# A hybrid decoder block on eight cores: the order of the long convolution's DRAM writes and reads on one DMA-issuing queue

### What is the reference?

```python
def mixer(xn, w_in, conv_a_w, conv_b_w, conv_b_bias, ln_b_gain, ln_b_bias, w_out):
    h = jnp.einsum("btd,de->bte", xn, w_in)
    b_gate, c_gate, h_a, glu_val, glu_gate = jnp.split(
        h, [W_A, 2 * W_A, 3 * W_A, 3 * W_A + W_B], axis=-1)
    y_a = b_gate * causal_depthwise_conv(c_gate * h_a, conv_a_w)
    g = glu_val * jax.nn.sigmoid(glu_gate)
    z = causal_depthwise_conv(g, conv_b_w) + conv_b_bias.astype(g.dtype)
    y_b = jax.nn.silu(layer_norm(z, ln_b_gain, ln_b_bias))
    y = jnp.concatenate([y_a, y_b], axis=-1)
    return jnp.einsum("bte,ed->btd", y, w_out)
# then: h += rms_norm(mix); ff = swiglu(rms_norm(h)); h += rms_norm(ff)
# D_MODEL 1024, SEQ 2048 a core, W_A = W_B = 512, D_FF 2816, 16 meta tokens
```

### Which lines change?

The four reads of unit m are issued in the same round as its write, behind the load of tile 8 + m, and wait for the landing of the write just issued; the next unit's write is issued behind them.

```diff
         for m in range(NU):
             write_g(m)
-            if m >= 1:
-                read_g(m - 1)
 
             if m < 8:
                 load_x(8 + m)
-        read_g(NU - 1)
+            read_g(m)
         sp.wait_ge(s_xn, NT + 1)
```

### What does the profiler show before the change?

One profiled execution on the slowest core, in us unless ns is written; L12 is line 12 of the kernel. 1 busy time (PEld: TensorE's weight loads), 2 busy tenths in 40 slices (PEclk: granted clock), 3 DMA queues, 4 the chain that ended last, 5 costly groups with the idle time before them and its releaser, 6 DMA issues.

```text
span 753.8 us, 11297 instructions; the slowest of 8 cores (748.2 to 753.8 us)
## 1 busy us (share of the span) xinstructions
PE 723.4 (96%) x3972; PEld 333.4 (44%) x3972; DVE 272.2 (36%) x451; ACT 233.0 (31%) x483; POOL 95.8 (13%) x171
## 2 busy tenths in 40 slices
PE   4988989999999999999999999999999999999995
PEld 2443434444444554444444444444444444444442
DVE  4246622356555883121212144443212121213333
ACT  5544623463335753111111142222111111112111
POOL 4300000001002323122211100000111111000000
PEclk9999999999999999999999999999999999999998
DMA  8997877145214999977765521112455545301111
GB/s 225 193 215 152 165 156 173 30 87 99 39 32 68 200 157 200 146 112 113 122 102 84 73 40 57 57 56 78 71 76 84 75 70 79 57 1 57 56 57 56
DMA packets 38536, 74.78 MB, mean 99 GB/s; under 512 B 4417, under 2 KB 14785, under 8 KB 38482
## 3 DMA queue, kind: packets, MB, share of 16 engines
q0 software_dynamic: 21600, 44.57, 37.7%
q1 hardware_dynamic: 16882, 29.50, 14.2%
HBM read 99.70 MB, written 10.53 MB: 146 GB/s over the span
## 4 chain that ended last, share of the span: by engine, by line
PE 87%; DMA 6%; ACT 2%; DVE 2%; issue 1%; SPq 1%; ACTq 0%; DVEq 0%
PE bank L351 55%; PE bank L581 20%; PE bank L538 7%; DMA sb_y<-x 3%; PE bank L415 2%; DMA gd<-sb_gt 1%; PE bank L507 1%; PE bank L358 1%; DMA sb_g4mem<-gd 1%; ACT sb_zb L613 1%; SPq L326 1%; ACT L619 1%; DVE sb_zb L795 1%; DVE sb_gt L821 0%; DVE sb_xnT L805 0%
## 5 line engine op out<-in xcount | busy, mean ns | idle before, releaser
L351 PE MATMUL bank<-sb_xn2T,sb_wr 128*128 128x512 bf16 x1408 | 304.2, 379 | 0.0
L351 PEld LDWEIGHTS bank<-sb_xn2T,sb_wr 128*128 128x128 bf16 x1408 | 137.8, 98 | 166.1
L581 PE MATMUL bank<-sb_w_down,sb_actb 128*128 128x512 bf16 x704 | 153.4, 379 | 0.0
L979 DVE TENSOR_TENSOR sb_actb<-bank,sb_sring 128x512 bf16<-128x512 f32 x88 | 60.8, 691 | 237.2 <-PE bank L351 236.4
L760 ACT ACTIVATE sb_sring<-bank 128x512 f32<-128x512 f32 x88 | 52.5, 597 | 243.2 <-PE bank L351 243.1
L581 PEld LDWEIGHTS bank<-sb_w_down,sb_actb 128*128 128x128 bf16 x704 | 68.6, 98 | 81.4
L351 PE MATMUL bank<-sb_xnT,sb_wr 128*128 128x512 bf16 (+1 forms) x448 | 87.6, 349 | 1.8 <-DVE sb_y L929 1.8
L351 PE MATMUL bank<-sb_xnT,sb_w_out 128*128 128x512 bf16 x256 | 60.9, 390 | 1.2 <-DVE sb_xnT L805 1.2
L351 PEld LDWEIGHTS bank<-sb_xnT,sb_wr 128*128 128x128 bf16 x448 | 38.6, 97 | 48.5 <-issue 5.0
L225 POOL DMA_DIRECT2D sb_wr<-w_gate x44 | 23.2, 528 | 279.7 <-PE bank L351 279.7
L538 PE MATMUL bank<-sb_w_out,sb_y 128*128 128x512 bf16 x256 | 56.9, 379 | 0.1
(11 more groups left out here) (92 smaller groups left out, 457.7 us busy)
## 6 DMA issues: line engine op xcount, KB each, us to landing
sb_wr<-w_gate POOLq DMA_DIRECT2D x44, 256.0 KB, 4.2
sb_wr<-w_up POOLq DMA_DIRECT2D x44, 256.0 KB, 4.7
sb_g4mem<-gd SPq DMA_DIRECT2D x64, 135.0 KB, 4.4
sb_y<-x SPq DMA_DIRECT2D x16, 512.0 KB, 8.1
sb_h<-x POOLq DMA_DIRECT2D x16, 512.0 KB, 7.3
out<-sb_h SPq DMA_DIRECT2D x16, 512.0 KB, 2.6
sb_w_down<-w_down POOLq DMA_DIRECT2D x22, 256.0 KB, 6.8
sb_wr<-w_in POOLq DMA_DIRECT2D x12, 256.0 KB, 5.3
```

The costliest lines, as they stand in the source:

```text
L351: mm = pe.matmul(bank[:, 0:ncol], w[:, k, :], src[:, k, col0:col0 + ncol], start=(k == 0), stop=(k == KD - 1))
L581: mm = pe.matmul(banks[bank_d(g) + dh][:, :], actb[:, f, j * 128:(j + 1) * 128], w_down[:, f, dh * 512:(dh + 1) * 512], start=(f == 0), st ...
L979: dve.tensor_tensor(out=actb[:, f, t2 * 512:(t2 + 1) * 512], in0=bank_u(n)[:, :], in1=sring[n % 2][:, :], op=ALU.mult).then_inc(s_act, 1)
```

### What were the times without the change?

| what | value |
|---|---|
| time, median of 3 runs | 758.0 us |
| profiled execution, its own time | 755.36 us |
| its span, slowest core (core 5) | 753.8 us |
| spans of the 8 cores | 748.2 to 753.8 us |
| TensorE busy | 723.4 us, 96% |
| VectorE, ScalarE, GpSimd busy | 272.2, 233.0, 95.8 us |
| issue to landing, median: 4 reads into `sb_g4mem`, 135 KB each | 4.4 us |
| issue to landing, median: input tile into `sb_y`, 512 KB | 8.1 us |

### What was expected?

TensorE (96% busy) was taken to bound the kernel; 8.5 us lost (3.5 + 3.5 for late tiles, 1 to 2 for new waits) against 7 won gave about +1.5 us, no change: 759.5 us, range 752 to 767.

### What happened to the run time?

The edit cost 1.1% of the run time.

The changed kernel takes 764.6 us against 755.8 us, medians of 6 runs each that were taken side by side: a ratio of 1.0106, with an interval of 1.0066 to 1.0146. The medians differ by 8.9 us, and the ratio alone would make it 8.0 us. The profiled execution took 763.64 us, and its slowest core (core 2) has a span of 762.0 us against 753.8 us.

What follows compares the result with a forecast made beforehand.

Steps and rivals of the forecast that it cites:

- The length of a round: SyncE's queue: own write's landing 4.78 us, then issuing four reads 1.93 us, about 6.8 us with gaps; TensorE's round 5.4 to 7.
- The gain: TensorE, stage of the 16 units: two waits for shifted copies and slow matmuls given back, 4.2 + 3.3 = 7.5 us; 7 taken.
- The price of the late tile loads: Input tile loads behind SyncE's longer rounds: load at 45.24 us and last at 73.3 us each late, some 3.5 us lost apiece.
- In the last four units ... the queue keeps up again: SyncE's queue, last four units: no tile loads, writes landing in 2 to 3 us, so it no longer falls behind.
- the term of 1 to 2 us for new short waits: Convolutions on TensorE whose copies now come barely in time: 1 to 2 us lost in new short waits.
- The strongest way to the other side: Queue behind every round; convolutions wait three or four times more, slow matmuls behind each: 768 us; slower by over 1%: 0.16.
- Taking 1.7 us off for each wait that goes: 32 matmuls behind each of two TensorE waits take 3.58 and 3.56 us, others 1.91; 3.3 us in all given back.

### Why was the prediction near on the time and far too low on the loss?

The prediction was 759.5 us, no change beyond 1%, with a range of 752 to 767; measured were 764.6 us against 755.8, slower by 1.06% (interval 0.66 to 1.46%). The time lies in the range, but the kernel lost 8 to 9 us where the sum had come to 1.5. The main cause: SyncE's queue issues in order, and the new order puts the landing of a write and the issuing of four reads one after the other ahead of the next write. Such a round, from one unit's write to the next unit's, took 6.9 us on average in the trace (16 writes from 28.10 to 131.87 us), while TensorE comes round every 5.4 us where nothing else holds it. The queue spent 60.2 us of the stage waiting for landings, against 6.3 us before. With the writes moved to ScalarE's queue and everything else left in the new order, the loss was gone (ratio 0.9993, interval 0.9975 to 1.0011). With the old order and a wait for the landing added behind the reads, nothing was lost (1.0002); with that wait ahead of the reads, the time was 1.5% longer (1.0152).

Point by point:

- The length of a round, predicted as 4.78 us of landing and 1.93 of issuing, about 6.8 us with gaps: right, 6.9 us.
- The gain, predicted as two waits of 2.0 and 2.2 us and the slow matmuls behind them, 7.5 us at most: the waits went as predicted, and TensorE stood 3.1 us ahead after the first. But the size was read from the slowest core. These two waits came to 4.2 us on that core and to 1.7 us in the mean of the 8 cores, and on no other core were the matmuls behind them slow, so that most cores had far less to win.
- The price of the late tile loads, predicted as 3.5 us twice: mis-sized. The first of the two was issued at 49.87 us, 4.6 us later than before, and yet it landed at 54.22 us where it had landed at 54.27, since it took 4.35 us and not 9.03. Before, the tile ahead of it was still in flight when it was issued (40.73 to 48.2 us); in the changed kernel that one had landed (43.57 to 48.5). The chain of waits of the changed kernel has it:

```profile
49.87 4.35 DMA sb_y<-x
```

  The last tile load went out only 1.3 us later (74.65 against 73.32). TensorE waited 2.63 us for the norm that needs that tile, which only capped the lead that it had won. The new order in the first eight units alone, which moves all the tile loads, cost 0.32% (0.10 to 0.55).
- "In the last four units ... the queue keeps up again", and with it the term of 1 to 2 us for new short waits: this is the step that failed. It took landing times of 2 to 3 us from the old order, where the last four writes landed in 3.2, 3.3, 1.9 and 1.8 us and each went out 3 us or more behind the last of the reads ahead of it. In the new order each write goes out 0.1 us behind four reads, and the last four landed in 4.6, 3.1, 3.5 and 2.4 us. The writes at 111.68, 119.51 and 124.59 us were followed by their reads 4.7, 3.3 and 3.7 us later, issuing took 1.7 to 3.5 us more, and the rounds were 7.8, 5.1 and 7.3 us. Nor did the trouble begin with the last four: the writes of the tenth to twelfth unit landed in 4.5, 5.9 and 5.4 us. From the tenth unit on TensorE waited 1.2, 2.1, 0.5 and 3.4 us for copies, 7.2 us in all, and two of these waits had slow matmuls behind them, 3.3 us more. It went from 1.8 us ahead at the ninth convolution to 8.5 us behind at the last. The new order in the last eight units alone cost 0.59% (0.37 to 0.80). Why the last writes landed later is open: with the writes on ScalarE's queue they landed in 4.8, 4.7, 2.9 and 2.2 us, no sooner, and nothing was lost.
- The strongest way to the other side, a queue that falls behind with three or four more waits and slow matmuls, 768 us, was the mechanism that came true. It was given too small a chance for a round that had already been worked out as 6.8 us against TensorE's 5.4.

That the time came as near as it did is partly luck. The sum started from 758.0 us, the median of 3 runs, and the median of 6 is 755.8. And 7 us were charged for the tiles, where one wait of 2.63 us is what the trace shows; that covered a good part of the 10 us of waits and slow matmuls that had been put at 1 to 2.

The Trainium skill, page "DMA: Bandwidth & Descriptors", section "Issuing engines are not separate DMA queues", says that transfers started by different engines run on the same 16 DMA engines, and that spreading them only saves the sequencer's issuing time. The runs agree in that the copies landed no sooner with the writes on another engine (median 4.4 us against 3.7). But the time that was saved, about 1% of the kernel, was more than issuing: it was also the time in which one sequencer stood waiting for a landing and held back a write that did not depend on it. The Trainium skill's page "DMA: Bandwidth & Descriptors" says in its section "Anatomy of one DMA — SWDGE (gpsimd) path", which follows a transfer issued by GpSimd, that any wait for a semaphore is made by the issuing sequencer and not by the DMA engines. The trace of the changed kernel agrees for SyncE: its queue stood still 16 times, 60.2 us in all, until a write had landed.

### What carries over to other kernels?

Before a wait is moved on a queue that issues in order, write down one round of that queue: if the wait has other issuing behind it, the two add up, and if the issuing goes ahead of it, they overlap, here 7.3 against 5.5 us in the rounds compared. Compare the sum with the round of the engine that bounds the kernel in its quickest stretch, not in the mean, as a queue that is only a little too slow falls further behind with every unit. And do not carry landing times over from the old order to the new: the last four writes landed in 1.8 to 3.3 us before and in 2.4 to 4.6 us after.

### What did the runs show of the hardware that was not expected?

- The same 512 KB tile landed in 9.03 us when the tile ahead of it was still in flight, and in 4.35 us when that one had landed; issued 4.6 us later, it arrived at the same time. Over the 8 tiles of the stage the median fell from 7.6 to 5.1 us.
- A wait of TensorE does not always slow the matmuls behind it. With the new order in the last eight units, 32 matmuls took 1.91 us behind a wait of 2.82 us, and 3.60 us behind one of 2.88 us; the granted clock was 1.00 in the first case (2.4 GHz) and 0.50 in the second (1.2 GHz). Taking 1.7 us off for each wait that goes, as the prediction did, is an upper bound.
- The issuing of four reads took 1.7 to 1.9 us in most rounds of the changed kernel and 2.4 to 3.5 us in five of the 16.
